# One inference step of a hybrid decoder layer on eight cores: a new order of five steps inside a block

### What is the reference?

```python
hn = rmsnorm(x, norm_g)
q, k, v, g, a_lr, z, xbc, dt_raw, gate_a, gate_b = split(hn @ w_in)
log_a = log_sigmoid(a_lr @ w_a2 + b_a2) / 16
o, S_new = gla_recurrence(q / 8, k, v, log_a, S0)
o = rmsnorm(o, gla_norm_g) * silu(g)
xbc = silu(causal_conv(xbc, buf, conv_w, conv_b))
xs, B, C = split(xbc)
y, h_new = ssd_recurrence(xs, softplus(dt_raw + dt_bias), -exp(a_log), B, C, h0)
y = rmsnorm((y + d_skip * xs) * silu(z), ssd_norm_g)
merged = sigmoid(gate_a) * (o @ w_br_gla) + sigmoid(gate_b) * (y @ w_br_ssd)
out = rmsnorm(x + merged @ w_out, final_norm_g)
```

### Which lines change?

Five steps change places in the list; nothing is computed differently. In the first slot `ccol` comes ahead of the next block's softplus and scan, and `xraw` of the next block's second x block ahead of `eb` and `dec`. In the second slot the residual sums `res` of the second half come ahead of the score mask `atm` and of the x tile of `norm_a`; `y`, `y1`, `h` and `yz` come ahead of the scaled x tile of `norm_b`; and `ysq`, `hbf` come ahead of Silu of B, with `ysq` first. TensorE's own order stays the same.

```diff
 # first_slot
+    out += [("ccol", *c)]
     out += nx(("softplus", n), ("dtexp", n), ("la", n), ("scan", n))
     out += at0(("zdt",), ("zdA",), ("zalrT",), ("zalr",), ("zwa",), ("zaadd",))
-    out += [("ccol", *c)] + rms + norm
+    out += rms + norm
...
-    out += nx(("x", n, 1), ("eb", n), ("ebl", n))
+    out += nx(("x", n, 1), ("xraw", n, 1), ("eb", n), ("ebl", n))
     out += [("dec", *c, 0), ("dec", *c, 1), ("sc", *c), ("xtok", *c), ("scm", *c), ("xdt", *c)]
-    out += nx(("xraw", n, 1), ("k", n, 0), ("k", n, 1), ("ktT", n, 0), ("ktT", n, 1))
+    out += nx(("k", n, 0), ("k", n, 1), ("ktT", n, 0), ("ktT", n, 1))
 # second_slot
-    out += pv(("fsq", p, 0), ("wo", p, 1))
+    out += pv(("fsq", p, 0), ("wo", p, 1), ("res", p, 1))
     out += norm_a[2:3]
     out += [("at", *c), ("atm", *c)]
     out += at7(("zg3",), ("zog",), ("zH", 0), ("zxb", 2))
-    out += norm_a[3:] + pv(("res", p, 1))
+    out += norm_a[3:]
...
     out += nx(("g", n, 3), ("gsil", n, 3), ("conv", n, 3), ("xsil", n, 3))
+    out += [("y", *c), ("y1", *c), ("h", *c), ("yz", *c)]
     out += norm_b[3:4]
-    out += [("y", *c), ("y1", *c), ("h", *c), ("yz", *c)]
...
-    out += nx(("z", n, 0), ("zsil", n, 0), ("z", n, 1), ("zsil", n, 1), ("conv", n, 4), ("xsil", n, 4))
-    out += [("hbf", *c), ("ysq", *c)]
+    out += nx(("z", n, 0), ("zsil", n, 0), ("z", n, 1), ("zsil", n, 1), ("conv", n, 4))
+    out += [("ysq", *c), ("hbf", *c)]
+    out += nx(("xsil", n, 4))
```

### Where does the old version spend its time?

The page is one execution under the profiler, slowest core; times in us unless marked ns, Lnnn a source line. Parts: engine busy times, 40 slices in busy tenths (PEclk is TensorE's granted clock), DMA queues, the critical chain, the costliest instruction groups (busy, mean ns, idle before and its releaser), DMA issues.

```text
span 714.9 us, 14794 instructions; the slowest of 8 cores (711.2 to 714.9 us)
## 1 busy us (share of the span) xinstructions
PE 579.8 (81%) x4764; PEld 422.2 (59%) x4764; DVE 432.9 (61%) x913; ACT 360.3 (50%) x731; POOL 145.4 (20%) x229
## 2 busy tenths in 40 slices
PE   1656867799888987898789888987899689648893
PEld 1444644578566855685568556855685578327431
DVE  3364445675766577557755775677567757687232
ACT  2666355745654466346644664466446546531120
POOL 5211002512300230023002300230021112234211
PEclk9977888999989999999999999999999889958897
DMA  8998991200220022002200130005010412643001
GB/s 238 342 257 190 159 174 37 92 1 2 79 100 1 2 73 105 2 1 74 105 2 1 68 110 1 2 10 165 6 30 32 133 31 60 152 119 105 22 30 40
DMA packets 16327, 56.39 MB, mean 79 GB/s; under 512 B 4566, under 2 KB 5369, under 8 KB 13820
## 3 DMA queue, kind: packets, MB, share of 16 engines
q1 hardware_dynamic: 12332, 38.57, 18.0%
q0 software_dynamic: 3776, 16.84, 10.2%
q10 hardware_dynamic: 144, 0.04, 0.1%
HBM read 50.63 MB, written 13.35 MB: 89 GB/s over the span
## 4 chain that ended last, share of the span: by engine, by line
PE 57%; DVE 13%; issue 12%; ACT 11%; DMA 2%; POOL 1%; DVEq 1%; SPq 0%; ACTq 0%; POOLq 0%
PE pb L774 15%; PE pb L561 11%; PE pb L797 8%; PE pb L786 7%; PE pb L662 3%; PE pb L638 3%; DMA wbrg<-w_units 2%; PE pb L824 2%; DVE xsT L1280 2%; ACT L990 2%; DVE cacc L1280 2%; DVE xr L1280 2%; PE pb L920 1%; ACT eb L990 1%; DVE xn L1505 1%
## 5 line engine op out<-in xcount | busy, mean ns | idle before, releaser
L561 PE MATMUL pb<-xnT,w_in_bf 128*128 128x256 bf16 (+1 forms) x1216 | 169.1, 294 | 47.4 <-ACT xsT L990 18.1
L561 PEld LDWEIGHTS pb<-xnT,w_in_bf 128*128 128x128 bf16 (+1 forms) x1216 | 120.0, 104 | 84.8 <-issue 57.5
L774 PE MATMUL pb<-xnT,w_in_bf 128*128 128x256 bf16 x1024 | 128.5, 281 | 2.8 <-DVE tmp L1515 2.6
L774 PEld LDWEIGHTS pb<-xnT,w_in_bf 128*128 128x128 bf16 x1024 | 101.5, 100 | 19.8 <-issue 4.3
L1692 POOL TENSOR_TENSOR mrgT<-tg 128x256 bf16<-128x256 f32 x64 | 51.1, 798 | 207.5 <-DVE tg L1280 205.4
L990 ACT ACTIVATE th<-pb 128x512 f32<-128x512 f32 x64 | 38.0, 594 | 89.9 <-PE pb L774 89.8
L1280 DVE SCALAR_TENSOR_TENSOR tg<-th,pb 128x512 f32<-128x512 f32 x64 | 43.8, 684 | 57.3 <-PE pb L786 45.4
L797 PE MATMUL pb<-wout,mrgT 128*128 128x512 bf16 x256 | 59.6, 387 | 0.5 <-POOL mrgT L1692 0.5
L1280 DVE SCALAR_TENSOR_TENSOR xsT<-xbc_raw,par,xsT 128x256 f32<-128x256 f32 x96 | 52.3, 545 | 7.6 <-ACT xbc_raw L990 0.5
L990 ACT ACT_TABLE_LOAD x35 | 44.9, 1283 | 11.0 <-DMA xt<-xp 6.8
L990 ACT ACTIVATE xbc_raw<-pb 128x256 f32<-128x256 f32 x48 | 18.5, 385 | 59.4 <-PE pb L561 59.0
(11 more groups left out here) (236 smaller groups left out, 954.4 us busy)
## 6 DMA issues: line engine op xcount, KB each, us to landing
xt<-xp SPq DMA_DIRECT2D x16, 512.0 KB, 4.0
xr<-xp SPq DMA_DIRECT2D x16, 512.0 KB, 4.0
yp<-xr POOLq DMA_DIRECT2D x16, 512.0 KB, 3.1
wout<-w_units SPq DMA_DIRECT2D x4, 1024.0 KB, 14.3
w_in_bf<-w_in POOLq DMA_DIRECT2D x4, 1024.0 KB, 24.4
w_in_bf<-w_units SPq DMA_DIRECT2D x3, 1024.0 KB, 21.0
wbrg<-w_units SPq DMA_DIRECT2D x2, 1024.0 KB, 18.6
wbrs<-w_units SPq DMA_DIRECT2D x2, 1024.0 KB, 22.0
```

The lines of the kernel that those rows point to most:

```text
L561: ins = eng.matmul(bank[b][0:m, 0:SC], lhsT=w_cols(name, kc, c0, m), rhs=xnT[s % 3][:, kc, :], start=kc == 0, stop=kc == 7)
L774: ins = eng.matmul(bv[:, j, :], lhsT=w_cols(gate, kc, (m % 4) * 128, 128), rhs=xnT[s % 3][:, kc, :], start=kc == 0, stop=kc == 7)
```

### How long did it take before?

| | |
|---|---|
| time, median of 3 runs | 717.04 us (716.64 to 719.07) |
| profiled execution, its own time | 716.46 us |
| span of its slowest core, core 7 (others from 711.2) | 714.9 us |
| TensorE matmul busy (PE) | 579.8 us, 81% |
| VectorE busy (DVE) | 432.9 us, 61% |
| ScalarE busy (ACT) | 360.3 us, 50% |
| GpSimd busy (POOL) | 145.4 us, 20% |
| chain that ended last | PE 57%, DVE 13%, issue 12%, ACT 11% |
| mean granted TensorE clock, eight cores | 0.919 to 0.929 |
| 335 to 406 us (one block): PE, DVE, ACT busy | 63.02, 46.12, 39.30 us of 71.00 |

### Did it help?

Faster: a run takes 4.2% less time than it did.

The changed kernel took 686.89 us (median of 4 runs, 686.46 to 687.11) against 717.25 us for the kernel before, run beside it: a ratio of 0.958, 95% interval 0.956 to 0.960. The profiled execution's slowest core is core 2, with a span of 684.9 us against 714.9.

The account below looks back on a forecast made before the run. TensorE was taken to work without a gap in each 71 us block except two stretches waiting for PSUM banks. Six middle blocks times (2.2 + 1.2), 20.4 us, less some 3, gave about 17 us: 700 us predicted, range 693 to 713.

Parts of the forecast that it names:

- the copies: First slot: scaled copies of the second x block ahead of four exponentials remove TensorE's 2.3 us wait; counted 2.2 us per block.
- the residual sums: Second slot: the sums (1.28 us) fit VectorE's idle time before the score mask; counted 1.2 us per block, not 1.7.
- the early copy of the cumulative sums: Counted as 0, since ScalarE sets the end there.
- the order around y: Second slot: scaled x tile behind y; silu of z and squares come earlier, a_lr waits for the tile; counted 0.
- some 3 us for new waits: Deduction from the six middle blocks' 20.4 us, leaving about 17 us.
- The way to slower, 724 us: Six blocks: TensorE waits for late x tile (1.2 us) and exponentials (1 us), gains swallowed by feeding engines; slower chance 0.07.

### Why was the prediction too small?

**The main cause of the 30.4 us** is that two PSUM banks for which TensorE waited in each block are given back earlier. Putting the copies of the second x block ahead of the exponentials took the kernel, alone, from 716.65 to 693.78 us; putting the residual sums ahead of the score mask took it, alone, to 702.81 us. With both, and with the early copy of the cumulative sums, but with the old order around y, it was 686.67 us, which is the whole change.

**Right: the copies.** The prediction said that ScalarE holds the second x block's bank through four exponentials, and that 2.2 us per block come free. In blocks 2 to 5 the wait for these copies fell from 10.6 to 1.4 us with this move alone, 2.3 us per block, and no other wait grew.

**Right in kind, too small: the residual sums.** The prediction counted 1.2 us per block, VectorE's saved work. With this move alone a second slot went from 31.20 to 29.53 us, 1.6 to 1.7 us, nearly the 1.7 us of TensorE's wait that the prediction had set aside.

**Right: the order around y.** It was counted as 0, because silu of z and the square of y come earlier while a_lr waits for the scaled x tile instead. That is what came: in blocks 2 to 5 the waits for silu of z (4.8 us) and for the square (4.0 us) are gone, and one of 8.2 us for the tile is there. Left out of the change, the kernel took 686.67 instead of 686.89 us; alone it cost 2.4 us, with 2.5 us more waiting for the cumulative sums in these blocks.

**Wrong: what the sum left out.** The sum was "6 middle blocks times (2.2 + 1.2) is 20.4 us, less some 3 us for new waits: about 17 us". It counts TensorE's waits in six blocks and nothing else. As a count of waits it came close: in the six blocks TensorE waited 18.6 us less (17.8 in the mean of the eight cores), against 17.4. The copies gave 2.3 us per block for 2.2 and the residual sums 1.7 for 1.2; all other waits together grew by 0.8 us per block, where the 3 us allowed 0.5. No row stood behind those 3 us, so their fit is luck: they stand for 5.0 us more before the B-C scores in blocks 2 to 5, 1.4 us more for a product of VectorE (tmp), and 2.6 us that went with the early cumulative sums, which were counted as 0. The steps that failed are two terms put at nothing without a reason:

- TensorE's busy time. In the six blocks it fell by 6.3 us, from 381.6 to 375.3, with the same instructions. By an estimate 2.7 us of this are the clock, below; the cause of the rest stays open.
- Everything outside the six blocks. The change gave 3.3 us up to block 1 and 1.8 us in the last one. The copies' move acts in the first block as well: with it alone block 1 began at 129.30 us instead of 133.02.

With the 1.2 us of waits these are the 12.6 us between the 17.4 of the sum and the 30.0 us of the spans.

**Missed altogether: the clock.** A wait was priced at its own length. In the kernel before, the wait of 2.29 us was followed by 24 products in 4.26 us at a granted clock of 0.63, and without the wait they took 2.79 us at 1.00. This is why each move alone gave so much. In the six blocks the lower of TensorE's two clock levels was granted for 25.9 us before, 10.2 with the copies moved, 19.8 with the sums moved and 20.5 with the whole change, where the half clock came back in about every block. TensorE's waiting time, in contrast, fell by 12.0 us with the copies alone and by 7.4 with the sums alone, and the whole change's 18.6 is nearly their sum. So the gains of the two moves alone, 22.9 and 13.8 us, add up to 36.7 and not to 30.4: the waits add up, the clock does not. With extra products in the changed kernel's two new waits, which kept the clock at 1.00 in blocks 2 to 5, it took 683.21 us.

**The way to slower, 724 us,** asked that the gains be swallowed by the engines that feed the next wait. (The two waits that it names, 1.2 and 1 us in six blocks, would make 730 us; 724 has the first alone.) The late tile did make TensorE wait, but behind the k products the chain was TensorE's own for the 23 us up to the next slot (23.20 us before, 23.21 after, from the first gate product), so nothing there could swallow the gains.

The cumulative sums' earlier copy was not tried by itself, nor were the moves of y and of its square separated; so what each of these three gives stays open.

### What carries over to other kernels?

Look on the releasing engine for what stands in front of the release: two short copies behind four exponentials, or two sums behind a mask that itself waits, hold a bank for 2 us although the engine could have given it back earlier. Price a TensorE wait not only by its length but also by the products behind it: compare their duration with the same products elsewhere and read the granted clock. Add up the whole span, its ends too, and not only the blocks in the middle. And try moves alone as well as together, since here the waits that they saved added up and the clock's share did not.

### What did the runs show of the hardware?

The clock of TensorE fell to its lower level behind waits of only 1 to 2.3 us, and not behind all of them. In the changed kernel the wait of 2.04 us before a_lr was followed by eight products in 1.66 us in one block (330.42) and in 1.03 us in another (464.36). The wait of 2.29 us before the second k product was followed by a clock of 0.63 in the kernel before and by 1.00 with the residual sums moved, with the same instructions on both sides of it. When that wait was filled, the fall moved to the second slot (eight products 1.86 us instead of 1.03) and the time stayed about the same (ratio 0.997). So which idle time is hit depends on more than its length, and here a gain from the clock came or went with a change of order elsewhere in the block.

The Trainium skill's page "TensorE: Matmul & The Clock Gate", section "A second HAM failure mode: psum-queue depth-cycling", says that a kernel that cycles through PSUM banks can idle briefly between groups of products often enough to make the clock swing between its two levels, and pay for it between bursts. The traces agree on the swing and its price, with 4.26 against 2.79 us for the same 24 products, and with the clock at 1.00 through the block of 66.32 us once extra products stood in the waits. They do not show that less idling means fewer swings: with the residual sums moved alone TensorE idled 24.5 us in blocks 2 to 5 and the clock stayed at 1.00 in the last three of them, while in the changed kernel it idled 17.1 us and the clock fell four times.
